# GpSimd multiplies chunks 4 to 7 of each block output by the spread root, in a two-layer diffusion trunk step

## The chip, the core and the metric

One core of one Trainium2 chip. The metric is device time in microseconds (us) of one execution, the median of several. Engines are called TensorE (PE in the profile, its weight loads PEld), VectorE (DVE), ScalarE (ACT), GpSimd (POOL) and SyncE (SP).

## The reference

Two layers (DEPTH = 2) over 128 context tokens and 512 latent tokens, 1024 channels, all in float32. Cut to what matters here:

```
def trunk_layer(x, mod, lp, row, col, ctx):
    sh1, sc1, g1, sh2, sc2, g2 = jnp.split(mod[:, None, :], 6, axis=-1)
    h = rmsnorm(x, lp['pre_mix_g']) * (1.0 + sc1) + sh1
    mix, c_kv, k_pe = token_mixing(h, lp, row, col, ctx)
    x = x + g1 * rmsnorm(mix, lp['post_mix_g'])
    h = rmsnorm(x, lp['pre_ffn_g']) * (1.0 + sc2) + sh2
    x = x + g2 * rmsnorm(conv_ffn(h, lp), lp['post_ffn_g'])
    return x, c_kv, k_pe
...
    mod_lat = jax.nn.silu(c) @ ada_w[l] + ada_b[l]
```

`token_mixing` is one input projection, four branches (attention, convolution, gated chunks, pooling), a gated merge and an output projection; `conv_ffn` is an up projection, a depthwise convolution with a gate, and a down projection.

## The kernel before

Activations lie with channels on the 128 partitions: `x`, `h` and the block output `yb` are 8 chunks of 128 channels x 640 tokens (DC = 8, TOK = 640). Every float32 product is made of three products of fp32r parts (hi*hi, hi*lo, lo*hi). Weights come in blocks of 128x512 through a ring of four slots: SyncE loads `w_raw`, GpSimd splits it into `w_hi` (L499) and `w_lo` (L503, a TENSOR_TENSOR of two SBUF inputs), TensorE multiplies (L570, `product`). VectorE, ScalarE and GpSimd each run a program of their own, in the order in which it is written, with semaphores between them; an outer loop over the layers is a hardware loop (`Fori`) on every engine.

A layer has these stages: p1 (input projection), attention and branches, merge, out, **gap2**, up, down, **tail**. At gap2 and at the tail the block output gets normalised and added to `x`, and the next `h` is made:

- TensorE sums squares over the partitions (L632, L652). VectorE makes the inverse roots of the output and, from it, of the new `x` (`output_norms`, `inverse_root`, some 30 instructions on 128x5), and puts each on diagonals (`diagonals`, L1464). TensorE spreads them to all partitions (`spread`, L640 and L641), ScalarE copies them to SBUF (`keep_inv_rms`, L1048): first `inv_rms` (its buffer is `sq_sum`), then the next root (`inv_next` or `inv_up`).
- VectorE then goes through the chunks (`next_h`): `update_x` multiplies a chunk of `yb` by `inv_rms` (L1540) and adds it to `x` (L1542); `hx` is `x` times gain and next root (L1567); ScalarE makes `h_hi` (L1059), VectorE `h_lo` (L1577). Updates run two chunks ahead.
- TensorE's first group of the next stage (`first_group`, L589) takes chunk after chunk: 24 matmuls for each, as soon as its `h_lo` is there. GpSimd has split the first four blocks of the stage before the gap and next splits a block when TensorE has used a slot.

Before layer 0 there is no block output: `yb` is cleared (L1615) and the same `next_h` runs with it. Ahead of it stands the preamble: the first 16 tiles of the conditioning weights come in four loads (`ada_pre`); of each load's four tiles TensorE takes two (L664) and VectorE two (L1516, L1518), whose sums over partitions TensorE makes later (L677); between them the squares of `x` are summed (L1446 on VectorE, L670 on TensorE).

In the down stage the gated activations `act` are split into parts just ahead of TensorE: `hi_part` on ScalarE (L1394), `lo_part` on VectorE (L1992), into two buffers each, by turns; TensorE's chunks are L983, and L1002 for the last ones. The parts of chunks 0 and 1 are made in the middle of the last up step (of 11). TensorE's down chunk 0 writes all four PSUM sets, one after another, and each must first be given back by ScalarE's copies of the last up step (L1360 to L1362, `up_x`).

Of the kernel before, what the change touches and what calls it, by code (L numbers as in the profile page):

```python
# [29 lines left out]
DEPTH = 2  # L30
# [35 lines left out]
SLOTS = 4  # L66
# [78 lines left out]
NSUM, NDIAG, NINV = 6, 6, 4  # L145
LAST4 = FFC - SLOTS
# [20 lines left out]
def trunk_kernel(nc, x_in, cond_in, w_ada, w_lin, w_merge, w_pair, params_in, tables_in, ctx_ckv, ctx_kpe, const_in,  # L167
                 y_out, ckv_out, kpe_out):
    with ExitStack() as ctx:
# [179 lines left out]
        x_new = sem("x_new")  # L349
        x_summed = sem("x_summed")  # L350
# [133 lines left out]
        def _(pool):  # L484
# [31 lines left out]
            with pool.Fori(0, DEPTH) as L:  # L516

                for s in range(SLOTS):
                    split(L, "p1", 0, 0, s, TILES, 1)
                split_linear(L, "p1", P1_BLOCKS // SLOTS, 1)  # L520
# [24 lines left out]
                split_linear(L, "up", UP_BLOCKS // SLOTS)  # L545
                split_linear(L, "down", DOWN_BLOCKS // SLOTS)


        @block.tensor
        def _(pe):  # L550
# [115 lines left out]

            pe.wait_ge(set_empty[3], 1)
# [5 lines left out]
            for i in range(ADA_LOADS):  # L673
                pe.wait_ge(ada_pre_summed, i + 1)
                for n, t in enumerate(pre_tiles(i)[1]):
                    for g in range(2):
                        last = pe.matmul(ps[:, 0, 2 * t + g:2 * t + g + 1], ada_pre_part[:, i, g, n, :], ones[:, 0:1], start=True, stop=True)  # L677
            last.then_inc(set_full[0], 1)
            with pe.Fori(0, DEPTH) as L:
# [346 lines left out]
        def _(ac):  # L1026
# [81 lines left out]
            with ac.Fori(0, DEPTH) as L:  # L1108
# [273 lines left out]
                def hi_part(n, k, i=0):  # L1382

                    if isinstance(i, int) and n in (FFC + 2, FFC + 3, 2 * FFC - 1):

                        ac.wait_ge(w_used[(n - 4) % SLOTS], ring_round(L, "down", (n - 4) // SLOTS + 2))
                    elif n >= 2 and n not in (FFC, FFC + 1, 2 * FFC - 3, 2 * FFC - 2):

                        ac.wait_ge(w_used[(n - 2) % SLOTS], ring_round(L, "down", (n - 2) // SLOTS + 2) + i)
# [4 lines left out]
                    ac.activation(a_part_of(n, True), src, ACT.Copy).then_inc(a_part, 1)  # L1394
# [18 lines left out]
                for k in range(3, 2 + SLOTS):  # L1413
                    hi_part(k, k)
# [21 lines left out]
        def _(dv):  # L1436
# [119 lines left out]
            def next_h(L, n, n_inv, hx, inv):  # L1556

                dv.wait_ge(inv_ready, n_inv - 1)
                update_x(0)
                dv.drain()  # L1560
                update_x(1)
                dv.drain()
                dv.wait_ge(inv_ready, n_inv)
                for c in range(DC + 1):
# [50 lines left out]
            dv.memset(yb[:, :, :], 0.0)  # L1615
# [27 lines left out]
            with dv.Fori(0, DEPTH) as L:  # L1643
# [311 lines left out]
                def up_step(i, last_step=False, trio=None, before=0):  # L1955
                    for q in range(2):
# [19 lines left out]
                        if last_step and q == 1:  # L1976
                            lo_part(2, 2)
# [10 lines left out]
                def lo_part(n, k, i=0):  # L1988
# [3 lines left out]
                    dv.tensor_tensor(a_part_of(n, False), src, a_part_of(n, True), ALU.subtract).then_inc(a_ready, 1)  # L1992
# [9 lines left out]
                for k in range(3, 2 + SLOTS):  # L2002
                    lo_part(k, k)
# [186 lines left out]
```

## Time and profile before

| | us |
|---|---|
| median of 3 runs (lowest, highest) | 2522.38 (2520.93, 2524.18) |
| the profiled execution | 2520.67 |
| its span, first to last instruction | 2518.9 |
| TensorE busy in the span | 2322.6 (92%) |
| VectorE busy | 1760.6 (70%) |
| GpSimd busy | 1419.6 (56%) |

The profile is of one execution. Stretches of it are given in us from the span's start.

### The profile page before, as it was taken

To read this page: it belongs to the slowest core of one execution; us is meant where nothing else is said; L and a number is where in the kernel's file an instruction comes from. 1 tells how busy PE (TensorE), PEld (TensorE's weight loads), DVE (VectorE), ACT (ScalarE), POOL (GpSimd) and SP (SyncE) were. 2 spreads that over 40 slices of the span, in tenths; PEclk is the share of its full clock that TensorE was granted. 3 is DMA by queue.
4 is the path that set the end of the run, shared out by engine and by line. 5 is a ranking of instruction groups with operands and counts; after the bars stand their busy time and mean duration, and the time that the engine had idled before them with its cause. 6 is when DMAs were issued, how large, how long until landed. Compare 5 with 4: busy or idle time off the path is not lost.

```text
span 2518.9 us, 43714 instructions
## 1 busy us (share of the span) xinstructions
PE 2322.6 (92%) x14742; PEld 2194.3 (87%) x14742; DVE 1760.6 (70%) x2240; ACT 626.6 (25%) x1181; POOL 1419.6 (56%) x1326
## 2 busy tenths in 40 slices
PE   6799899999988999999969889999999699999996
PEld 5796569999987999999959756899999699999985
DVE  7768775445489888866684886653556888888566
ACT  1213351111132323233221235311012222232232
POOL 1458655555554666655435777355556366665551
PEclk9999999999998999999979999999999799999997
DMA  6120103433421333322213101234334133332221
GB/s 227 52 67 14 38 18 113 124 99 117 127 88 47 122 96 124 96 67 67 70 29 93 35 12 32 74 116 127 98 119 126 38 97 121 100 102 82 75 64 53
DMA packets 100401, 212.06 MB, mean 84 GB/s; under 512 B 10176, under 2 KB 17728, under 8 KB 100288
## 3 DMA queue, kind: packets, MB, share of 16 engines
q1 hardware_dynamic: 83584, 148.97, 19.9%
q10 hardware_dynamic: 16704, 61.64, 6.9%
q8 instruction: 63, 1.03, 0.2%
q14 instruction: 50, 0.41, 0.1%
HBM read 207.66 MB, written 2.92 MB: 84 GB/s over the span
## 4 chain that ended last, share of the span: by engine, by line
PE 47%; DVE 21%; DVEq 18%; issue 6%; ACT 5%; DMA 2%; ACTq 1%; POOL 0%; SPq 0%; POOLq 0%
PE ps L570 27%; PE ps L983 9%; DVEq L1975 4%; DVEq L1521 4%; DVE ada_part L1518 4%; DVEq L1973 3%; PE ps L762 2%; PE ps L589 2%; DVE up_y L1970 2%; PE ps L846 2%; DVE sq_sum L1446 2%; DVE x L1542 1%; DVEq L1507 1%; DVE yb L1540 1%; ACT up_y L1374 1%
## 5 line engine op out<-in xcount | busy, mean ns | idle before, releaser
L499 POOL TENSOR_SCALAR w_hi<-w_raw 128x512 fp32r<-128x512 f32 x552 | 384.4, 696 | 911.3 <-PE ps L570 302.6
L503 POOL TENSOR_TENSOR w_lo<-w_raw,w_hi 128x512 fp32r<-128x512 f32 (+2 forms) x576 | 780.0, 1356 | 83.1 <-issue 5.0
L570 PE MATMUL ps<-h_hi,w_hi 128*128 128x320 f32 x2688 | 618.3, 311 | 3.1 <-POOL w_lo L503 3.1
L570 PE MATMUL ps<-h_lo,w_hi 128*128 128x320 f32 x2688 | 614.0, 310 | 0.0
L570 PE MATMUL ps<-h_hi,w_lo 128*128 128x320 f32 x2688 | 613.7, 310 | 0.0
L570 PEld LDWEIGHTS ps<-h_hi,w_hi 128*128 128x128 f32 x2688 | 449.7, 188 | 5.3 <-POOL w_lo L503 2.8
L570 PEld LDWEIGHTS ps<-h_lo,w_hi 128*128 128x128 f32 x2688 | 450.7, 188 | 0.0
L570 PEld LDWEIGHTS ps<-h_hi,w_lo 128*128 128x128 f32 x2688 | 450.6, 188 | 0.0
L1518 DVE SCALAR_TENSOR_TENSOR ada_part<-ada_raw,cond,ada_part 128x384 f32<-128x384 f32 x448 | 365.1, 855 | 17.1
L1970 DVE SCALAR_TENSOR_TENSOR up_y<-up_x,par,up_y 128x644 f32<-128x644 f32 x176 | 220.7, 1293 | 41.2 <-ACT up_y L1374 34.5
L1992 DVE TENSOR_TENSOR a_lo<-act,a_hi 128x640 fp32r<-128x640 f32 x80 | 127.8, 1601 | 108.4 <-ACT a_hi L1394 105.6
L1913 DVE SCALAR_TENSOR_TENSOR mtmp<-gate_t,ps 128x640 f32<-128x640 f32 x48 | 39.2, 817 | 173.5 <-ACT gate_t L1306 134.7
L983 PE MATMUL ps<-a_hi,w_hi 128*128 128x320 f32 x576 | 134.9, 316 | 16.8 <-DVE a_lo L1992 16.8
L1306 ACT ACTIVATE gate_t<-ps,half_gate 128x640 f32<-128x640 f32 x64 | 51.1, 798 | 332.3 <-PE ps L570 328.9
L983 PE MATMUL ps<-a_lo,w_hi 128*128 128x320 f32 x576 | 133.6, 314 | 0.0
L983 PE MATMUL ps<-a_hi,w_lo 128*128 128x320 f32 x576 | 133.4, 313 | 0.0
L1380 ACT ACTIVATE up_t<-up_y 128x644 f32<-128x644 f32 x44 | 32.7, 743 | 395.4 <-DVE up_y L1970 395.4
L983 PEld LDWEIGHTS ps<-a_hi,w_hi 128*128 128x128 f32 x576 | 98.3, 192 | 19.4 <-issue 10.7
L1394 ACT ACTIVATE a_hi<-act 128x640 fp32r (+1 forms) x80 | 58.9, 739 | 216.8 <-PE ps L983 216.4
L530 POOL TENSOR_TENSOR conv_acc<-conv_acc,conv_tmp 128x655 f32<-128x655 f32 x60 | 103.1, 1718 | 8.8
L589 PE MATMUL ps<-h_hi,w_hi 128*128 128x320 f32 x256 | 63.1, 329 | 46.4 <-DVE h_lo L1577 46.4
L983 PEld LDWEIGHTS ps<-a_lo,w_hi 128*128 128x128 f32 x576 | 98.7, 192 | 0.0
(288 smaller groups left out, 3795.3 us busy)
## 6 DMA issues: line engine op xcount, KB each, us to landing
w_raw<-in_w_lin_dram SPq DMA_DIRECT2D x360, 256.0 KB, 2.6
ada_raw<-in_w_ada_dram ACTq DMA_DIRECT2D x32, 1536.0 KB, 6.5
w_raw<-in_w_merge_dram SPq DMA_DIRECT2D x144, 256.0 KB, 2.7
ada_pre<-in_w_ada_dram ACTq DMA_DIRECT2D x4, 2048.0 KB, 18.8
w_raw<-in_w_merge_dram SPq DMA_DIRECT2D x48, 128.0 KB, 2.0
pw<-in_w_pair_dram SPq DMA_DIRECT2D x8, 640.0 KB, 3.8
x<-in_x_dram ACTq DMA_DIRECT2D x8, 320.0 KB, 14.7
out_y_dram<-x SPq DMA_DIRECT2D x8, 320.0 KB, 2.2
```

Of the source, the lines that this page charges most:

```text
L499: pool.tensor_scalar(w_hi[:, s, 0:n * P], raw, 1.0, 0.0, ALU.mult, ALU.add)
L503: last = pool.tensor_tensor(w_lo[:, s, part], w_raw[:, s, part], w_hi[:, s, part], ALU.subtract)
L530: pool.tensor_tensor(conv_acc[:, 0, 0:CLEN], conv_acc[:, 0, 0:CLEN], dst, ALU.add)
L570: last = pe.matmul(ps[:, 2 * s + j, 0:HALF], w, a[:, j * HALF:(j + 1) * HALF], start=(k == 0 and i == 0), stop=(k == total - 1 and i == 2))
L589: last = pe.matmul(ps[:, 2 * s + j, 0:HALF], w, a[:, j * HALF:(j + 1) * HALF], start=(k == 0 and i == 0), stop=(k == DC - 1 and i == 2))
L983: last = pe.matmul(ps[:, 2 * s + j, 0:HALF], w, a[:, j * HALF:(j + 1) * HALF], start=(start and i == 0), stop=(stop and i == 2))
L1518: last = dv.scalar_tensor_tensor(out=acc[:, g, 0:n, :], in0=w, scalar=cond[:, k, g:g + 1], in1=acc[:, g, 0:n, :], op0=ALU.mult, op1=ALU.add)
L1521: dv.drain()
L1970: last = dv.scalar_tensor_tensor(out=up_y[:, j, :], in0=up_x[:, j, 1 + tap:1 + tap + CONV_TOK], scalar=col("ffn_dw", v, tap), in1=up_y[:, ...
L1973: dv.drain()
L1975: dv.drain()
L1992: dv.tensor_tensor(a_part_of(n, False), src, a_part_of(n, True), ALU.subtract).then_inc(a_ready, 1)
```

## The change

GpSimd multiplies chunks 4 to 7 of `yb` by `inv_rms` (`scale_later`), four times in all: in gap2 of both layers, between the layers, and at the end. VectorE keeps chunks 0 to 3 and for the others waits for `y_scaled`. GpSimd does it between the split of the next stage's first four blocks and the rest of its splits.

Other edits come with it. The loop over the layers is written out on VectorE and GpSimd. At layer 0 no update runs and `yb` isn't cleared. TensorE takes all four tiles of the fourth conditioning load, the column sums of the first load stand ahead of the sums of squares, and VectorE sums the squares right after three loads. After the last layer the root of the new `x` is not made. Two more buffers serve down chunks 2 and 3, the parts of chunks 0 and 1 are made at the start of the last up step, and those of 2 and 3 in its middle.

```diff
@@
+LATER = 4
@@
-            spare = (FFC, FFC + 1, 2 * FFC - 3, 2 * FFC - 2)
+            spare = (2, 3, FFC, FFC + 1, 2 * FFC - 3, 2 * FFC - 2)
@@
-            return t[0::2], t[1::2]
+            return (t, t[0:0]) if i == ADA_LOADS - 1 else (t[0::2], t[1::2])
@@
-            with pool.Fori(0, DEPTH) as L:
+            def scale_later(n, n_inv):
+
+                pool.wait_ge(inv_ready, n_inv)
+                for c in range(LATER, DC):
+                    pool.tensor_tensor(yb[:, c, :], yb[:, c, :], inv_rms[:, :], ALU.mult).then_inc(y_scaled, 1)
+
+            for L in range(DEPTH):
 
                 for s in range(SLOTS):
                     split(L, "p1", 0, 0, s, TILES, 1)
+                if L > 0:
+                    scale_later(2 * L - 1, L * NINV + 1)
                 split_linear(L, "p1", P1_BLOCKS // SLOTS, 1)
@@
-                split_linear(L, "up", UP_BLOCKS // SLOTS)
+                for s in range(SLOTS):
+                    split(L, "up", 0, 0, s, TILES)
+                scale_later(2 * L, L * NINV + 3)
+                split_linear(L, "up", UP_BLOCKS // SLOTS, 1)
                 split_linear(L, "down", DOWN_BLOCKS // SLOTS)
+            scale_later(2 * DEPTH - 1, DEPTH * NINV + 1)
@@
+            columns(0)
             pe.wait_ge(set_empty[3], 1)
             pe.wait_ge(x_summed, 1)
...
-            for i in range(ADA_LOADS):
...
+            for i in range(1, ADA_LOADS - 1):
+                last = columns(i)
             last.then_inc(set_full[0], 1)
@@
-                        if last and j == 3:
-
-                            hi_part(0, 0)
-                            hi_part(1, 1)
+                        if last and j % 2 == 0:
+
+                            hi_part(j, j)
+                            hi_part(j + 1, j + 1)
                         ac.wait_ge(set_full[j], set_use(L, "up", j, 1) + i)
@@
+                if dst_next is None:
+                    dv.sem_inc(set_empty[3], 1)
+                    return
                 dv.tensor_tensor(nw_a, ps[:, 6, NBLK:2 * NBLK], rstd, ALU.mult)
@@
-            def update_x(c):
-
-                dv.tensor_tensor(yb[:, c, :], yb[:, c, :], inv_rms[:, :], ALU.mult)
-                dv.drain()
+            def update_x(c, n):
+
+                if c < LATER:
+                    dv.tensor_tensor(yb[:, c, :], yb[:, c, :], inv_rms[:, :], ALU.mult)
+                    dv.drain()
+                else:
+                    dv.wait_ge(y_scaled, n * (DC - LATER) + c - LATER + 1)
                 return dv.tensor_tensor(x[:, c, :], x[:, c, :], yb[:, c, :], ALU.add)
@@
-                    if c + 2 < DC:
-                        update_x(c + 2)
+                    if n > 0 and c + 2 < DC:
+                        update_x(c + 2, n - 1)
                         dv.drain()
@@
-            dv.memset(yb[:, :, :], 0.0)
@@
-            for i in range(ADA_LOADS):
+            for i in range(ADA_LOADS - 1):
                 dv.wait_ge(ada_pre_loaded[i], 16)
-                if i == ADA_LOADS - 1:
-                    for c in range(DC):
-                        add_square(sq_sum, c % 2, 0, SQ_PRE + c)
-                    dv.sem_inc(x_summed, 1)
...
+            for c in range(DC):
+                add_square(sq_sum, c % 2, 0, SQ_PRE + c)
+            dv.sem_inc(x_summed, 1)
@@
-            with dv.Fori(0, DEPTH) as L:
+            for L in range(DEPTH):
@@
-                        if last_step and q == 1:
-                            lo_part(0, 0)
-                            lo_part(1, 1)
+                        if last_step:
+                            lo_part(2 * q, 2 * q)
+                            lo_part(2 * q + 1, 2 * q + 1)
```

GpSimd, where the second layer begins: before, this is the start of the loop's body, which both layers run (the rows are the last of the four first blocks and the first block after them).

```order
L499 TENSOR_SCALAR w_hi<-w_raw 128x512
L503 TENSOR_TENSOR w_lo<-w_raw,w_hi 128x128 x4
L509 UNCONDITIONAL_BRANCH
L509 ISA
L499 TENSOR_SCALAR w_hi<-w_raw 128x512
L503 TENSOR_TENSOR w_lo<-w_raw,w_hi 128x512
```

The same place of the second layer in the change (`yb` is the block output, `sq_sum` the buffer of `inv_rms`):

```order
L501 TENSOR_SCALAR w_hi<-w_raw 128x512
L505 TENSOR_TENSOR w_lo<-w_raw,w_hi 128x128 x4
L522 TENSOR_TENSOR yb<-yb,sq_sum 128x640 x4
L511 UNCONDITIONAL_BRANCH
L511 ISA
L501 TENSOR_SCALAR w_hi<-w_raw 128x512
```

The four multiplications stand between the blocks that are split ahead and the inner loop that splits the rest; in gap2 they stand alike.

VectorE, before the first `h` of layer 0 and of every layer, before (the updates of chunks 0 and 1, then `hx` of chunk 0):

```order
L1552 SCALAR_TENSOR_TENSOR mod_a<-mod,par 128x16
L1553 COPY mod_b<-mod 128x16
L1558 ISA
L1540 TENSOR_TENSOR yb<-yb,sq_sum 128x640
L1542 TENSOR_TENSOR x<-x,yb 128x640
L1540 TENSOR_TENSOR yb<-yb,sq_sum 128x640
L1542 TENSOR_TENSOR x<-x,yb 128x640
L1563 REGISTER_ALU
L1567 SCALAR_TENSOR_TENSOR hx<-x,mod_a,inv_next 128x128
```

The same place of layer 0 in the change:

```order
L1578 SCALAR_TENSOR_TENSOR mod_a<-mod,par 128x16
L1579 COPY mod_b<-mod 128x16
L1594 SCALAR_TENSOR_TENSOR hx<-x,mod_a,inv_next 128x128
L1594 SCALAR_TENSOR_TENSOR hx<-x,mod_a,inv_next 128x512
L1594 SCALAR_TENSOR_TENSOR hx<-x,mod_a,inv_next 128x128
L1594 SCALAR_TENSOR_TENSOR hx<-x,mod_a,inv_next 128x512
L1604 SCALAR_TENSOR_TENSOR h_lo<-hx,mod_b,h_hi 128x128
```

The updates are gone from layer 0, and with them a register instruction ahead of a wait.

VectorE in the last up step, before (`up_y` is the convolution, `up_t` and `act` the gate, `a_lo` the parts for the down stage):

```order
L1970 SCALAR_TENSOR_TENSOR up_y<-up_x,par,up_y 128x644 x4
L1978 REGISTER_ALU
L1979 SCALAR_TENSOR_TENSOR up_t<-up_t,up_y 128x644
L1984 SCALAR_TENSOR_TENSOR act<-up_t,up_y 128x128
L1984 SCALAR_TENSOR_TENSOR act<-up_t,up_y 128x512
L1990 ISA
L1992 TENSOR_TENSOR a_lo<-act,a_hi 128x640
```

The same step in the change:

```order
L2018 TENSOR_TENSOR a_lo<-act,a_hi 128x640 x2
L1995 SCALAR_TENSOR_TENSOR up_y<-up_x,par,up_y 128x644 x4
L2004 SCALAR_TENSOR_TENSOR up_t<-up_t,up_y 128x644
L2009 SCALAR_TENSOR_TENSOR act<-up_t,up_y 128x128
L2009 SCALAR_TENSOR_TENSOR act<-up_t,up_y 128x512
L2018 TENSOR_TENSOR b_lo<-act,b_hi 128x640 x2
L1995 SCALAR_TENSOR_TENSOR up_y<-up_x,par,up_y 128x644 x4
```

Two low parts moved ahead of the step's first convolution, and two more came to where those stood.

## Rows read from the trace of the kernel before

**Rows 1.** The page: busy time of each engine (share of the span).

```profile
PE 2322.6 (92%) x14742; PEld 2194.3 (87%) x14742; DVE 1760.6 (70%) x2240; ACT 626.6 (25%) x1181; POOL 1419.6 (56%) x1326
```

**Rows 2.** TensorE's waits in 0-110, 675-830, 1260-1340 us: total, times, longest.

```profile
PE ps L589 <- DVE h_lo L1577: 11.3, 4, 8.4
...
PE ps L589 <- DVE h_lo L1577: 10.0, 3, 7.8
...
PE ps L589 <- DVE h_lo L1577: 14.3, 4, 10.9
```

**Rows 3.** Timeline, preamble and first group: start, us, engine, line [idle before <-releaser].

```profile
15.74 27.43 PE L664 MATMUL ps<-cond,ada_pre 128*128 128x2 f32 x128 [15.74 <-DMA ada_pre<-in_w_ada_dram]
49.70 2.26 PE L670 MATMUL ps<-const,sq_sum 128*128 128x1 f32 x10 [6.52 <-DVEq L1447]
51.82 7.04 PE L677 MATMUL ps<-const,ada_pre_part 128*128 128x1 f32 x32
57.03 0.59 DVE L1635 MEMSET sq_sum<- 128x640 f32 x1
...
63.85 0.77 ACT L1048 ACTIVATE inv_next<-ps 128x128 f32<-128x128 f32 x2 [4.75 <-PE ps L641]
65.65 1.02 DVE L1567 SCALAR_TENSOR_TENSOR hx<-x,mod_a,inv_next 128x128 f32<-128x128 f32 x2 [0.17 <-issue]
72.22 0.90 PE L589 MATMUL ps<-h_hi,w_hi 128*128 128x320 f32 x2 [8.40 <-DVE h_lo L1577]
...
97.03 1.01 DVE L1577 SCALAR_TENSOR_TENSOR h_lo<-hx,mod_b,h_hi 128x128 fp32r<-128x128 f32 x2 [0.16 <-ACT h_hi L1059]
107.48 0.56 PE L570 MATMUL ps<-h_hi,w_hi 128*128 128x320 f32 x2 [1.51 <-POOL w_lo L503]
```

**Rows 4.** VectorE beside GpSimd: timeline of two places; one group by form.

```profile
781.47 1.81 POOL L503 TENSOR_TENSOR w_lo<-w_raw,w_hi 128x512 fp32r<-128x512 f32 x1
782.05 1.91 DVE L1540 TENSOR_TENSOR yb<-yb,sq_sum 128x640 f32<-128x640 f32 x1
...
1272.44 1.70 POOL L503 TENSOR_TENSOR w_lo<-w_raw,w_hi 128x128 fp32r<-128x128 f32 x4
1272.99 0.34 DVE L1458 SCALAR_TENSOR_TENSOR small<-small 128x5 f32<-128x5 f32 x1
...
L538 POOL TENSOR_TENSOR conv_acc<-conv_acc,conv_tmp 128x655 f32<-128x655 f32 x36 | 56.8, 1578 | 5.3
```

**Rows 5.** Timeline, gap2 of layer 0.

```profile
754.38 0.77 ACT L1048 ACTIVATE sq_sum<-ps 128x128 f32<-128x128 f32 x2 [11.63 <-PE ps L641]
756.07 0.82 DVE L1464 TENSOR_TENSOR diag_up<-const,small 128x640 f32<-128x640 f32 x1
767.24 0.87 PE L589 MATMUL ps<-h_hi,w_hi 128*128 128x320 f32 x2 [7.79 <-DVE h_lo L1577]
```

**Rows 6.** Timeline, between the layers, VectorE.

```profile
1283.27 0.18 DVE L1646 TENSOR_SCALAR half_gate<-par 128x32 f32<-128x32 f32 x1 [2.36 <-issue]
```

**Rows 7.** Timeline, from up to down in layer 0.

```profile
1086.04 5.89 DVE L1970 SCALAR_TENSOR_TENSOR up_y<-up_x,par,up_y 128x644 f32<-128x644 f32 x4 [0.97 <-ACT up_y L1374]
1095.69 0.26 ACT L1360 ACTIVATE up_x<-ps 128x128 f32<-128x128 f32 x1
1097.25 0.90 PE L983 MATMUL ps<-a_hi,w_hi 128*128 128x320 f32 x2 [5.12 <-DVE a_lo L1992]
```

**Rows 8.** Busy by stretch: length, PE PEld DVE ACT POOL (instructions), clock, DMA, GB/s.

```profile
1097.30:1101.00 3.70, 3.70 (x14) 3.70 (x15) 3.62 (x5) 0.25 (x1) 0.00 (x0) 0.50 0.21 71
...
1110.00:1150.00 40.00, 40.00 (x275) 40.00 (x274) 18.37 (x12) 8.38 (x12) 22.50 (x23) 1.00 0.25 73
```

**Rows 9.** Timeline, the end.

```profile
2499.76 0.77 ACT L1048 ACTIVATE sq_sum<-ps 128x128 f32<-128x128 f32 x2 [9.10 <-PE ps L641]
2501.83 0.82 DVE L1540 TENSOR_TENSOR yb<-yb,sq_sum 128x640 f32<-128x640 f32 x1
...
2515.44 0.82 DVE L1542 TENSOR_TENSOR x<-x,yb 128x640 f32<-128x640 f32 x1
```

More of the change, by code:

```diff
@@ L349, in trunk_kernel @@
         x_new = sem("x_new")
+        y_scaled = sem("y_scaled")
         x_summed = sem("x_summed")
@@ L665, in _, with columns @@
                                          start=(k == 0), stop=(k == DC - 1))
+            def columns(i):
+                pe.wait_ge(ada_pre_summed, i + 1)
+                for n, t in enumerate(pre_tiles(i)[1]):
+                    for g in range(2):
+                        last = pe.matmul(ps[:, 0, 2 * t + g:2 * t + g + 1], ada_pre_part[:, i, g, n, :], ones[:, 0:1], start=True, stop=True)
+                return last
+            columns(0)
             pe.wait_ge(set_empty[3], 1)
@@ L671, in _ @@
             last.then_inc(set_full[3], 1)
-            for i in range(ADA_LOADS):
[L674 to L677, printed above, removed]
+            for i in range(1, ADA_LOADS - 1):
+                last = columns(i)
             last.then_inc(set_full[0], 1)
@@ L1012, in _ @@
                         down_chunk(q, c0 + k, (c0 + k) // SLOTS, (c0 + k) % SLOTS, c0 + k, k == 0, False)
-                    with pe.Fori(0, (FFC - 6) // SLOTS) as i:
+                    for k in range(2, 6):
+                        down_chunk(q, c0 + k, (c0 + k) // SLOTS, (c0 + k) % SLOTS, c0 + k, False, False)
+                    with pe.Fori(1, (FFC - 6) // SLOTS) as i:
                         for k in range(2, 6):
-                            down_chunk(q, i * SLOTS + (c0 + k), i + (c0 + k) // SLOTS, (c0 + k) % SLOTS, c0 + k, False, False)
+                            down_chunk(q, i * SLOTS + (c0 + k), i + (c0 + k) // SLOTS, (c0 + k) % SLOTS, c0 + k + SLOTS, False, False)
                     if q == 0:
@@ L1382, in hi_part @@
                 def hi_part(n, k, i=0):
-                    if isinstance(i, int) and n in (FFC + 2, FFC + 3, 2 * FFC - 1):
+                    if isinstance(i, int) and n in (4, 5, FFC + 2, FFC + 3, 2 * FFC - 1):
                         ac.wait_ge(w_used[(n - 4) % SLOTS], ring_round(L, "down", (n - 4) // SLOTS + 2))
-                    elif n >= 2 and n not in (FFC, FFC + 1, 2 * FFC - 3, 2 * FFC - 2):
+                    elif (n >= 4 or not isinstance(i, int)) and n not in (FFC, FFC + 1, 2 * FFC - 3, 2 * FFC - 2):
                         ac.wait_ge(w_used[(n - 2) % SLOTS], ring_round(L, "down", (n - 2) // SLOTS + 2) + i)
@@ L1411, in outputs @@
                             square_of_scaled(DC // 2 + s, down_sq2, L * 2 * DC + DC + DC // 2 + s)
-                for k in range(3, 2 + SLOTS):
-                    hi_part(k, k)
+                hi_part(5, 5)
                 with ac.Fori(1, (FFC - 2) // SLOTS) as i:
@@ L1556, in next_h @@
             def next_h(L, n, n_inv, hx, inv):
[L1558 to L1562, printed above, removed]
+                if n > 0:
+                    dv.wait_ge(inv_ready, n_inv - 1)
+                    update_x(0, n - 1)
+                    dv.drain()
+                    update_x(1, n - 1)
+                    dv.drain()
                 dv.wait_ge(inv_ready, n_inv)
@@ L1976, in up_step @@
                         if last_step and q == 1:
-                            lo_part(2, 2)
+                            lo_part(4, 4)
                         dv.wait_ge(up_tanh, L * FFC + (q + 1) + i * 2)
@@ L1999, in _ @@
                 up_step(FFC // 2 - 1, last_step=True)
-                for k in range(3, 2 + SLOTS):
-                    lo_part(k, k)
+                lo_part(5, 5)
                 with dv.Fori(1, (FFC - 2) // SLOTS - 1) as i:
@@ L2036, in _ @@
                 dv.sem_inc(sum_ready, 1)
-                output_norms(L, "tail", diag, diag_next)
+                output_norms(L, "tail", diag, diag_next if L < DEPTH - 1 else None)
             dv.wait_ge(inv_ready, DEPTH * NINV + 1)
             for c in range(DC):
-                update_x(c).then_inc(x_new, 1)
+                update_x(c, 2 * DEPTH - 1).then_inc(x_new, 1)
                 dv.drain()
```

7 lines of the change are left out of this document (4 added, 3 removed).

## The prediction

> **What bounds the kernel now.** I read the page's busy times first, then TensorE's waits, then the timelines of the places that the diff touches. TensorE is busy for 92% of the span [rows 1]; about 196 us are left in which it isn't. Inside the long stages it hardly ever waits, so an edit there costs or gives nothing, unless it stops TensorE. What the change can move are the short stretches in which TensorE stands and VectorE works alone: the preamble, the gaps between stages, the start of the down stage, and the end. In the gaps it waits for the first `h_lo` once and long (8.4, 7.8 and 10.9 us in the three stretches shown), and then some more, for single chunks: 2.9, 2.2 and 3.4 us, the totals less the longest [rows 2]. So a gap is worth two numbers: when the first `h_lo` is there, and whether VectorE keeps ahead of TensorE afterwards.
>
> **The preamble and layer 0's first group.** TensorE's 64 conditioning products take 27.43 us, 0.43 each, without a pause from 15.74 [rows 3], so the fourth load was there when it was wanted. 80 of them end at 15.74 + 34.3 = 50.0. The first load's column sums are a quarter of 7.04, 1.8, and the sums of squares take 2.26: they end at 54.0, against 51.96 before. VectorE, though, could not use them before 57.03, since it was summing the fourth load; now it is free and goes on at 54.1, 2.9 earlier. From there to `inv_next` nothing changes: 60.9 for 63.85 [rows 3]. `hx` of chunk 0 then came at 65.65, after two updates that ended later than the root; without them it follows the root directly, at 61.8. Between `hx` and TensorE's start lay 6.57 us [rows 3], of which two more updates take 3.6 (four instructions of 0.82 [rows 9] with 0.08 between): TensorE starts at about 65.0 in place of 72.22. Its group ran until 107.48 - 1.51 = 105.97, 33.75 us of which 2.9 were waits [rows 2, 3]; without updates VectorE needs some 2.1 us a chunk, at most 3.6 beside GpSimd's splits, and TensorE 3.5, so these go: it ends at 65.0 + 30.85 = 95.9. The next weights are only fetched once the last `h_lo` is made; that took 107.48 - 98.04 = 9.4 us. The last chunk is done between 80 and 90, so the next stage starts between 95.9 and 99.5. That is -11.6 to -8 against 107.48. I take -11.6, as the middle (85 + 9.4) doesn't reach TensorE's own end. The DMAs and the arrival of `x` stay where they were. The removed clearing of `yb` lay beside the wait for the first load: nothing.
>
> **GpSimd's multiplies in gap2.** The trace has no GpSimd multiply of 640 columns; the nearest is its two-input instruction of 655, 1.58 us [rows 4]. VectorE's takes 0.82. GpSimd is idle there, so its own time is free; what isn't is VectorE's. A VectorE multiply that started at 782.05 during a GpSimd instruction (781.47 to 783.28) took 1.91 us and ended 0.68 after it [rows 4]: it stood for 1.09. Even 128x5 instructions, at home some 0.17 long, take 0.34 beside back-to-back GpSimd instructions of 0.425 [rows 4]: one of VectorE's for each of GpSimd's. By these rows four multiplies cost VectorE between 4 x 1.09 = 4.4 and 4 x 1.58 = 6.3 us. The Trainium skill ("SBUF — State Buffer", section "Who interferes with whom") says that a VectorE instruction with two SBUF inputs and a GpSimd instruction that reads SBUF exclude each other for the whole instruction. The row at 782.05 agrees; the rule's strictest reading is the upper end, and with it in all gaps the whole sum would come out 4 us higher.
>
> In gap2 `inv_rms` is there at 755.15; VectorE is then in its last tiny instructions ahead of `diag_up` at 756.07 [rows 5]. GpSimd's four start at about 755.3, each letting one of these through, so the diagonals come some 5.4 us later, and with them the second root, `hx` and `h_lo`: TensorE starts at 772.6 instead of 767.24 [rows 5]. The saved multiplies (four of 0.9) lie later, in the updates that run two chunks ahead; they give VectorE back its lead, so the 2.2 us of later waits go [rows 2]. Net +3.2 in each layer, +6.4 in all; bounds +2.2 and +4.1 each. GpSimd's next splits wait for TensorE's first chunk and aren't delayed; behind the multiplies nothing is due.
>
> **Between the layers** the same +5.4 at the start, 3.4 of later waits gone [rows 2], and VectorE's loop is no longer closed: the 2.36 us before `half_gate`, in which it waited for nothing that the profile shows [rows 6], go. Net -0.4; bounds -1.4 and +0.5.
>
> **The end.** The updates started at 2501.83 after the second root; without it they start when the copy is done, 2500.6 [rows 9]: -1.2. Four multiplies less: -3.6. Four times GpSimd's company: +4.4 to +6.3. About 0 (-0.4 to +1.5).
>
> **The down stage.** TensorE finished up at 1097.25 - 5.12 = 1092.13 and waited for the low part of chunk 0 [rows 7]; then it ran at half clock, 14 matmuls in 3.70 us against 275 in 40 later [rows 8], so that the 24 of chunk 0 ended near 1103. With the parts ready, two of four PSUM sets can be written at once (12 matmuls, 1.8 us). But set 2 must be copied out first, and that waits for the convolution that ended at 1091.93 [rows 7]. Two low parts now stand ahead of it on VectorE and two high parts on ScalarE, and two more high parts ahead of the copy. I put these at 2.0 and 1.35 us together (instructions of 0.8 to 1.9 and of 0.7). Set 2 is free at about 1096.9, set 3 at 1098.9, some 2.3 after its old time, the end of the copies that began at 1095.69 [rows 7]. So the wait isn't removed but split: 3.0 and 1.1 us with six matmuls between. Chunk 0 ends near 1100 if the clock stays, near 1101.5 if it drops again. I take -2.3 a layer, -4.6; bounds -1.4 and -3.5 each.
>
> **Waits with constants.** With the layer loop written out, VectorE computes fewer semaphore values. Such waits show as 0.17 us ahead of an instruction [rows 3]. Some lie on the path in attention: -1.0, between 0 and -4.
>
> **Sum.** -11.6 + 6.4 - 0.4 + 0 - 4.6 - 1.0 = -11.2. The profiled execution took 2520.67, so 2509.5 like it. The median of the runs lies 1.7 above: 2511. With every bound at its best -20 (2502), at its worst -0.6 (2522). Its own range is 2504 to 2517. A measurement of this kernel can tell about 0.2% from no change, that is 5 us.
>
> **Rivals.** (1) *Given back.* The late weights hold the preamble's gain at 8, the down wait only changes its reason, and each gap pays 6.3: -0.6, about 2522. For it: VectorE has two-input instructions without end in the gaps. Against: the preamble's gain rests on instructions that are simply gone. (2) *GpSimd nearly free.* If its multiplies meet VectorE's waits and cost half, 2.7 a gap, gap2 gives +0.5 each, the layers' border -3.1, the end -2.1: with the -17.2 of preamble, down and constants the sum is -21.4, about 2501, less if they cost nothing. For it: VectorE waits for TensorE's spread and ScalarE's copies in the gap. Against: at 755.3 it has instructions ready for the next 12 us. (3) *Slower: long GpSimd instructions.* GpSimd's multiplies run 2.3 us each, as its most contended splits might, and VectorE stands for all of it: 9.2 a gap, so +7.0 twice, +3.4 between the layers, +4.4 at the end. That is +21.8 against the same -17.2: +4.6, about 2527. It decides from about 2.3 us an instruction; against it stands the 1.58 of rows 4.
>
> **Chances.** Forecast (2504 to 2517) 0.62; rival 1 (2517 to 2527) 0.18; rival 2 (below 2504) 0.14; rival 3 0.06. The range reaches into rivals 1 and 2, 2500 to 2519. Faster by over 0.2% means below 2517: 0.76; within 0.2%: 0.18; slower: 0.06.
>
> **What would show it.** Right: TensorE's first chunk of layer 0 at 65 and its next stage by 97 to 100; the first `h_lo` of gap2 later by 4.4 to 6.3 us, with single waits gone after it; no pause before `half_gate`; TensorE's 5.1 us at down replaced by two shorter waits for ScalarE's copies; GpSimd's multiplies at 1.6 to 2.1 us. Wrong: if the fourth load comes after 36 us, TensorE's conditioning products end later than 50 and the preamble's gain shrinks; if the multiplies are longer than 2.1, or GpSimd starts them only after VectorE's diagonals, the gaps go the other way.

## The result, and where the time went

The changed kernel takes 2493.63 us (median of 4 runs, 2492.0 to 2494.14) beside 2522.06 for the kernel before (4 runs): ratio 0.9885, 95% interval 0.9868 to 0.9902, 28 us faster. The forecast was 2511 with 2500 to 2519: the direction was right, the size was not. The profiled execution took 2494.14, its span is 2492.3, 26.6 less than before.

To see where, I took the same TensorE instruction in both traces at each border between stages (the sums of squares, the first product of a group, and so on) and subtracted the starts. Each stage's share, in us (minus is a gain); "head" ends, and "between" the layers too, with the first product behind the first group; "mixing" goes from there to the sums of gap2 (p1 to out), "gap2" to the first product behind its group, "up, down" to the tail's sums:

| | head | mixing 0 | gap2 0 | up, down 0 | between | mixing 1 | gap2 1 | up, down 1 | end | sum |
|---|---|---|---|---|---|---|---|---|---|---|
| changed | -13.9 | -0.6 | +2.2 | -5.8 | -2.8 | -1.5 | +1.9 | -5.9 | -0.2 | -26.6 |
| forecast | -11.6 | * | +3.2 | -2.3 | -0.4 | * | +3.2 | -2.3 | 0 | -11.2 |

(* -1.0 for waits with constants, wherever they lie.) Every term came out on the favourable side of its forecast, and down the most.

**Head**, TensorE's timeline (start, duration, line, tiles, idle time before):

```profile
48.96 1.84 PE L685 MATMUL ps<-const,ada_pre_part 128*128 128x1 f32 x8
50.66 2.27 PE L692 MATMUL ps<-const,sq_sum 128*128 128x1 f32 x10
57.43 0.80 PE L654 MATMUL ps<-diag_next,const 128*128 128x128 f32 x2 [1.08 <-DVE diag_next L1484]
63.94 0.63 PE L603 MATMUL ps<-h_hi,w_hi 128*128 128x320 f32 x1 [4.00 <-DVE h_lo L1604]
...
93.58 0.46 PE L584 MATMUL ps<-h_hi,w_hi 128*128 128x320 f32 x2
```

and the waits of that stretch, 50 to 110 us (total, times, longest):

```profile
PE ps L603 <- DVE h_lo L1604: 4.0, 1, 4.0
PE ps L654 <- DVE diag_next L1484: 1.1, 1, 1.1
```

The wait of 8.4 [rows 2] is 4.0, the three single waits are gone, and the next stage starts at 93.58 where it was 107.48 [rows 3].

**Gap2 of layer 0**, GpSimd's timeline, then VectorE's:

```profile
740.74 7.20 POOL L522 TENSOR_TENSOR yb<-yb,sq_sum 128x640 f32<-128x640 f32 x4 [12.45 <-ACT sq_sum L1069]
```

```profile
740.74 0.17 DVE L1478 SCALAR_TENSOR_TENSOR small<-small 128x5 f32<-128x5 f32 x1
740.98 1.34 DVE L1480 SCALAR_TENSOR_TENSOR small<-small 128x5 f32<-128x5 f32 x1
742.40 2.07 DVE L1484 TENSOR_TENSOR diag_up<-const,small 128x640 f32<-128x640 f32 x1
744.40 2.15 DVE L1564 TENSOR_TENSOR yb<-yb,sq_sum 128x640 f32<-128x640 f32 x1
746.62 2.00 DVE L1568 TENSOR_TENSOR x<-x,yb 128x640 f32<-128x640 f32 x1
748.70 0.82 DVE L1564 TENSOR_TENSOR yb<-yb,sq_sum 128x640 f32<-128x640 f32 x1
```

Four GpSimd multiplies of 1.80 us, and exactly four VectorE instructions beside them are 1.2 to 1.3 us too long (0.17 became 1.34, 0.82 became 2.0 to 2.15); the fifth, at 748.70, is its own length again. From the sums to TensorE's first product it is 26.35 us (730.99 to 757.34), 21.77 before (745.47 to 767.24 [rows 5]): 4.6 later. TensorE, before, then in the change:

```profile
745.47 2.27 PE L632 MATMUL ps<-const,sq_sum 128*128 128x1 f32 x10 [5.47 <-DVEq L1447]
```

```profile
730.99 2.26 PE L646 MATMUL ps<-const,sq_sum 128*128 128x1 f32 x10 [5.37 <-DVEq L1467]
...
757.34 0.87 PE L603 MATMUL ps<-h_hi,w_hi 128*128 128x320 f32 x2 [10.31 <-DVE h_lo L1604]
```

In return TensorE waits only once:

```profile
PE ps L603 <- DVE h_lo L1604: 10.3, 1, 10.3
```

(waits from 710 to 830 us). The 2.2 us of later waits [rows 2] are gone, so 2.2 of the 4.6 stay.

**Between the layers** VectorE's pause of 2.36 [rows 6] is gone, but the same four hold-ups have come, three of them shown here:

```profile
1263.15 1.42 DVE L1480 SCALAR_TENSOR_TENSOR small<-small 128x5 f32<-128x5 f32 x1
1264.64 2.07 DVE L1484 TENSOR_TENSOR diag_next<-const,small 128x640 f32<-128x640 f32 x1
1266.64 1.51 DVE L1671 TENSOR_SCALAR half_gate<-par 128x32 f32<-128x32 f32 x1
```

**Down of layer 0**, TensorE, with the windows view of the stretch behind the second wait (its columns: busy time of the engines, granted clock, DMA share, GB/s):

```profile
1079.23 0.45 PE L1002 MATMUL ps<-a_hi,w_hi 128*128 128x320 f32 x2
...
1082.68 0.56 PE L1002 MATMUL ps<-a_hi,w_hi 128*128 128x320 f32 x2 [1.53 <-ACTq L1385]
...
1084.51 0.90 PE L1002 MATMUL ps<-a_hi,w_hi 128*128 128x320 f32 x2 [0.68 <-ACTq L1385]
1085.20 0.74 PE L1002 MATMUL ps<-a_lo,w_hi 128*128 128x320 f32 x2
```

```profile
1084.50:1087.70 3.20, 3.19 (x12) 3.20 (x13) 2.13 (x3) 1.66 (x2) 1.99 (x2) 0.51 0.25 68
```

TensorE goes from up to down without a pause. The wait of 5.12 [rows 7] has become 1.53 and 0.68, and half clock lasts 3.2 us, where all 24 matmuls of chunk 0 ran at it in the kernel before:

```profile
1097.25:1103.60 6.35, 6.35 (x24) 6.35 (x25) 3.90 (x5) 0.30 (x1) 0.00 (x0) 0.52 0.12 41
```

The copies that give the sets back wait for a convolution that ends 0.5 us after up's last product (0.2 before it in the kernel before [rows 7]):

```profile
1074.56 5.29 DVE L1995 SCALAR_TENSOR_TENSOR up_y<-up_x,par,up_y 128x644 f32<-128x644 f32 x4 [0.34 <-ACT up_y L1395]
```

More is gained later in the stage, at a wait that the change left as it was, 2.08 us for `a_lo`. In the kernel before TensorE runs at half clock behind it:

```profile
1174.06 0.56 PE L1002 MATMUL ps<-a_hi,w_hi 128*128 128x320 f32 x2 [2.08 <-DVE a_lo L1992]
1175.10:1178.20 3.10, 3.10 (x13) 3.10 (x12) 1.21 (x2) 1.69 (x4) 0.00 (x0) 0.50 0.17 63
```

In the changed kernel it keeps its full clock:

```profile
1157.25 0.56 PE L1021 MATMUL ps<-a_hi,w_hi 128*128 128x320 f32 x2 [2.08 <-DVE a_lo L2018]
1157.25:1161.70 4.45, 4.45 (x30) 4.45 (x31) 2.24 (x3) 3.07 (x8) 0.00 (x0) 1.00 0.23 63
```

**End**, GpSimd and VectorE:

```profile
2474.29 8.38 POOL L522 TENSOR_TENSOR yb<-yb,sq_sum 128x640 f32<-128x640 f32 x4 [24.27 <-ACT sq_sum L1069]
```

```profile
2475.15 2.00 DVE L1568 TENSOR_TENSOR x<-x,yb 128x640 f32<-128x640 f32 x1
2477.24 1.98 DVE L1564 TENSOR_TENSOR yb<-yb,sq_sum 128x640 f32<-128x640 f32 x1
```

The updates start 9.2 us after the sums (2465.04 to 2474.25), 10.5 before, and take 15.5 us in place of 14.4 to the end of the last.

### The profile page after: what moved, and what is told of

It reads as the page before. It is cut to its first block, busy times and chain, and to the rows that moved or that the text cites. A ratio compares the mean times of both kernels' runs of the same rounds, so it can differ in the third digit from the quotient of the medians.

```text
span 2492.3 us, 43310 instructions
## 1 busy us (share of the span) xinstructions
PE 2321.6 (93%) x14766; PEld 2195.9 (88%) x14766; DVE 1740.5 (70%) x2175; ACT 625.4 (25%) x1181; POOL 1449.6 (58%) x1342
## 4 chain that ended last, share of the span: by engine, by line
PE 51%; DVE 20%; DVEq 16%; ACT 6%; issue 5%; DMA 2%; ACTq 1%; POOL 0%; POOLq 0%; SPq 0%
PE ps L584 27%; PE ps L1002 8%; PE ps L603 4%; DVEq L2000 4%; DVEq L1544 4%; DVE ada_part L1541 4%; DVEq L1998 3%; PE ps L781 2%; DVE up_y L1995 2%; PE ps L865 2%; DVE sq_sum L1466 1%; DVEq L1530 1%; DVE x L1568 1%; ACT up_y L1395 1%; PE ps L1021 1%
## 5 line engine op out<-in xcount | busy, mean ns | idle before, releaser
L2018 DVE TENSOR_TENSOR a_lo<-act,a_hi 128x640 fp32r<-128x640 f32 x76 | 122.1, 1611 | 101.5 <-ACT a_hi L1415 99.2
L1002 PE MATMUL ps<-a_hi,w_hi 128*128 128x320 f32 x544 | 126.6, 314 | 12.1 <-DVE a_lo L2018 7.5
L1002 PE MATMUL ps<-a_lo,w_hi 128*128 128x320 f32 x544 | 125.1, 311 | 0.0
L1002 PE MATMUL ps<-a_hi,w_lo 128*128 128x320 f32 x544 | 124.7, 310 | 0.0
L1002 PEld LDWEIGHTS ps<-a_hi,w_hi 128*128 128x128 f32 x544 | 91.5, 190 | 15.8 <-DVE a_lo L2018 10.3
L1002 PEld LDWEIGHTS ps<-a_lo,w_hi 128*128 128x128 f32 x544 | 92.1, 190 | 0.0
## 6 DMA issues: line engine op xcount, KB each, us to landing
x<-in_x_dram ACTq DMA_DIRECT2D x8, 320.0 KB, 15.4
```

The lines of the kernel that those rows point to most:

```text
L1002: last = pe.matmul(ps[:, 2 * s + j, 0:HALF], w, a[:, j * HALF:(j + 1) * HALF], start=(start and i == 0), stop=(stop and i == 2))
L2018: dv.tensor_tensor(a_part_of(m, False), src, a_part_of(m, True), ALU.subtract).then_inc(a_ready, 1)
```

## The experiments

Medians are set beside runs of the kernel before on the same chip. The share of each stage is worked out as above. The mixing stages are not steady: the changed kernel itself shows -0.6 in the first of them in one profile and +1.5 in another, so some 2 us of any sum there aren't the edits'. Nor is a gap: of the first group's 192 matmuls behind it, 10 to 25 run at half clock in one profile or another, each some 0.12 us longer. By that the changed kernel's gap2 of layer 0 is +2.2 in its first profile (22 of them) and +1.4 in the next (15).

| | before | this | ratio, 95% interval | head | gap2 0, 1 | up, down 0, 1 | between | end |
|---|---|---|---|---|---|---|---|---|
| all_on_vectore | 2520.71 | 2488.24 | 0.9868 (0.9853, 0.9883) | -13.6 | -0.4, -0.7 | -6.7, -6.4 | -4.0 | -1.3 |
| two_on_gpsimd | 2520.71 | 2490.27 | 0.9878 (0.9863, 0.9894) | -13.2 | -0.1, -0.7 | -6.2, -6.3 | -2.9 | -0.7 |
| down_alone | 2520.71 | 2512.54 | 0.9965 (0.9952, 0.9979) | -0.2 | +0.4, -0.4 | -6.4, -6.0 | 0 | 0 |
| loop_alone | 2520.71 | 2514.56 | 0.9975 (0.9966, 0.9984) | -0.7 | -0.6, -0.9 | +0.7, 0 | -3.1 | -0.2 |
| early_parts | 2521.46 | 2519.16 | 0.9987 (0.9978, 0.9996) | +0.8 | 0, 0 | -0.4, -0.1 | 0 | -0.2 |
| head_alone | 2521.46 | 2500.85 | 0.9916 (0.9903, 0.993) | -14.0 | -0.7, -1.2 | +0.1, +0.5 | -4.3 | +0.3 |
| two_late | 2521.46 | 2490.37 | 0.9874 (0.9859, 0.9889) | -13.5 | +0.5, 0 | -6.4, -5.8 | -2.5 | -0.7 |
| after_second_root | 2521.46 | 2492.4 | 0.9886 (0.9871, 0.9901) | -12.8 | +1.3, +0.4 | -6.7, -5.8 | -3.0 | +0.3 |
| title_alone | 2520.95 | 2519.99 | 0.9994 (0.9985, 1.0003) | +0.4 | +1.0, +0.7 | -0.4, -0.5 | -1.7 | +1.1 |
| fourth_alone | 2520.95 | 2515.53 | 0.9976 (0.9966, 0.9985) | -5.0 | +0.4, 0 | +0.1, -0.3 | -1.4 | +0.4 |
| changed_again | 2520.95 | 2492.61 | 0.9888 (0.9872, 0.9903) | -13.4 | +1.4, +2.0 | -6.7, -5.9 | -2.8 | -0.2 |
| h_lo_first | 2520.95 | 2486.85 | 0.9865 (0.985, 0.988) | -12.6 | -0.6, -1.3 | -5.2, -4.6 | -4.0 | -1.3 |

### GpSimd's multiplies

VectorE multiplies all chunks (all_on_vectore), or with LATER = 6 all but two (two_on_gpsimd); changed_again is the changed kernel itself:

```diff
-LATER = 4
+LATER = 8
```

> The changed kernel with LATER = 8: VectorE multiplies all eight chunks, GpSimd none; everything else stays. Times are to be set beside the changed kernel's 2493.6 us. Theory (GpSimd's multiplies cost more than they give): in the changed trace the four of them lengthen VectorE's instructions beside them by 4.6 to 5.1 us ahead of the first h_lo in each gap and the end by 1.0; what they save is single waits later in the group, 2.2 to 3.4 us a gap before the change. So TensorE's first group starts some 4.7 us earlier in each of the three gaps, 2 to 3 us of waits inside the group come back, and the time falls by 5 to 8 us, to 2486 to 2489. Forecast as made (+3.2 twice, +2.0, +1.2 for GpSimd's part): 9.6 us less, 2484. Rival (the gain that was not forecast comes from GpSimd's share of the work): later waits of 5 us or more a gap come back, and the time is 2494 to 2500.

> The changed kernel with LATER = 6: GpSimd multiplies chunks 6 and 7 alone. Theory: cost and gain go with the number of multiplies, so half of the step to all on VectorE: first h_lo 2.3 us earlier in each gap than in the changed kernel, 2490 to 2491. Rival: the last two chunks are the ones whose multiplies meet GpSimd's splits on VectorE, so two give all that four give and cost half: 2486 to 2489, at or below the kernel with all on VectorE.

> The changed kernel itself, beside the other kernels on one chip: 2492 to 2494, 4 to 6 us above the kernel with all multiplies on VectorE (2488.2).

Without GpSimd's help the kernel is faster: 2488.24 beside 2493.63, and 2492.61 for the changed kernel in a run of its own. Each less the kernel before beside it, that is 4.0 to 4.1 us, and the single runs don't overlap (2487.81 to 2490.26 beside 2492.0 to 2494.84). By stages the four multiplies cost 2.7 in each gap2, 1.3 between the layers and 1.1 at the end, 7.7 in all; the unsteady mixing stages hide the difference, so the cost is known only as 4 to 8 us. TensorE's waits in gap2 of layer 0 (710 to 830 us), all on VectorE:

```profile
PE ps L603 <- DVE h_lo L1604: 10.0, 3, 7.8
```

Two on GpSimd, the same stretch:

```profile
PE ps L603 <- DVE h_lo L1604: 7.8, 1, 7.8
PE ps L646 <- DVEq L1467: 5.4, 1, 5.4
PE ps L654 <- DVE diag_up L1484: 4.7, 1, 4.7
```

The start and the later waits trade against each other. Two multiplies delay `diag_up` by 2.5 (4.7 for 2.2) and save the 2.2 of later waits: neither won nor lost. The third and fourth delay the start by as much again and have nothing left to save. The time, 2490.27, lies halfway, where the theory had it, but not by its reason: the cost doesn't go with the number. In gap2 two multiplies are as good as none; they lose 1.1 us between the layers and 0.5 at the end.

Starting GpSimd later:

```diff
-                    scale_later(2 * L - 1, L * NINV + 1)
+                    scale_later(2 * L - 1, L * NINV + 2)
...
-                scale_later(2 * L, L * NINV + 3)
+                scale_later(2 * L, L * NINV + 4)
```

> The changed kernel, but in the gaps GpSimd starts its four multiplies when the second root is spread, not the first; at the end as changed. Theory (each multiply holds up one VectorE instruction by 1.2 us wherever it falls): the second spread comes as early as with all on VectorE, but hx, updates and the first h_lo behind it take 4 to 5 us longer, so TensorE's first group starts where it does in the changed kernel: 2493 to 2495. Rival (the cost is in the chain of tiny instructions ahead of the second root, which VectorE's longer instructions don't share): the start comes 3 us or more earlier than in the changed kernel, 2485 to 2488.

2492.4: the theory, if just below its range. The second spread comes early, and the cost then falls on `hx` and the updates; VectorE, then TensorE:

```profile
746.58 3.53 DVE L1594 SCALAR_TENSOR_TENSOR hx_up<-x,mod_a,inv_up 128x128 f32<-128x128 f32 x2
750.04 2.15 DVE L1564 TENSOR_TENSOR yb<-yb,sq_sum 128x640 f32<-128x640 f32 x1
752.27 1.99 DVE L1568 TENSOR_TENSOR x<-x,yb 128x640 f32<-128x640 f32 x1
```

```profile
743.12 0.79 PE L654 MATMUL ps<-diag_up,const 128*128 128x128 f32 x2 [2.23 <-DVE diag_up L1484]
...
758.26 0.61 PE L603 MATMUL ps<-h_hi,w_hi 128*128 128x320 f32 x1 [12.64 <-DVE h_lo L1604]
```

The spread waits 2.2 in place of 4.7 (changed), the group 12.6 in place of 10.3. Later still, behind the first `h_lo`, with two multiplies and none at the end:

```diff
                 pool.wait_ge(inv_ready, n_inv)
+                pool.wait_ge(h_ready, (n + 1) * DC + 1)
```

> The changed kernel, but GpSimd multiplies chunks 6 and 7 alone, only after the first h_lo of the gap is made, and none at the end. With two multiplies right after the first root the group began 2.1 us later and the later waits (2.2 us) went: nothing won, nothing lost against all on VectorE. Theory (a multiply costs VectorE 1.2 us wherever VectorE is busy, and it is busy until the group's last chunks): the group starts as with all on VectorE, 11.5 us earlier than before in gap2 of layer 0, and the cost shows as waits for chunks 1 and 2, up to 2 us, against waits for the late chunks saved: 2487 to 2489, no difference to all on VectorE beyond 1 us. Rival (behind TensorE's first chunk, which runs at half clock, VectorE has time to spare): start early and no waits in the group, 2 us less a gap, 2483.

2490.37, no better than all on VectorE, above the theory's range, and the rival is out. The start is as early as with all on VectorE (21.4 us behind the sums), the group 1 us longer (34.4 for 33.4), with four waits in gap2 of layer 0:

```profile
PE ps L603 <- DVE h_lo L1604: 10.3, 4, 7.8
```

The multiplies on the kernel before (with both layer loops written out, and layer 0's empty updates on VectorE):

```diff
+                if c < LATER or n < 0:
                     dv.tensor_tensor(yb[:, c, :], yb[:, c, :], inv_rms[:, :], ALU.mult)
...
+                    dv.wait_ge(y_scaled, n * (DC - LATER) + c - LATER + 1)
```

> The kernel before with GpSimd's four multiplies in the gaps and at the end, and with VectorE's and GpSimd's loops over the layers written out, which they need; layer 0's empty updates, preamble, down stage and the second root at the end as before. Writing out VectorE's loop alone gave 6.0 us (2514.6 beside 2520.7). Theory (the multiplies cost 2.7 in each gap2, 1.2 between the layers, 1.0 at the end: 7.6): the loop's gain is eaten, 2521 to 2523, no change against before. Forecast as made for GpSimd's part (9.6): 2524. Rival (the multiplies pay where VectorE is later and slower than in the changed kernel): 2514 or less.

No difference to before (0.9985 to 1.0003; 2519.99, 1 us below the theory's range): the loop's 6 us are eaten. Against loop_alone the multiplies cost 1.6, 1.4, 1.6 and 1.4 by stages, 6.0 in all, and 5.2 by the two medians, each less its own before. GpSimd's own written-out loop is in this; no run has it alone.

The order on VectorE, all multiplies there:

```diff
-                    if n > 0 and c + 2 < DC:
-                        update_x(c + 2, n - 1)
-                        dv.drain()
                     if c >= 1:
...
                         last.then_inc(h_ready, 1)
+                    if n > 0 and c + 2 < DC:
+                        update_x(c + 2, n - 1)
+                        dv.drain()
```

> The changed kernel with all multiplies on VectorE (2488.2) and, in the gaps, the order of VectorE's work on a chunk changed: hx, then h_lo of the chunk before, and only then the update two chunks ahead. Theory (the start of the group decides, and VectorE's distance from chunk to chunk stays 3.9 us): the first h_lo comes 1.8 us earlier in each of the three gaps and the group is as long as it was, so 5.4 us less, 2483. Rival (VectorE's last chunks bound the group, not the first): the waits inside the group grow by the same 1.8, 2488.

The rival held in the gaps. The first wait fell to 6.0, and the total stayed:

```profile
PE ps L603 <- DVE h_lo L1601: 10.2, 4, 6.0
```

Its time, 2486.85, can't be told from 2488.24. It is the fastest kernel of the study in name only; what beats the changed kernel is leaving the multiplies on VectorE.

### The down stage

down_alone has all of the change's edits to the parts and buffers of the stage, early_parts this alone:

```diff
-                        if last and j == 3:
+                        if last and j == 0:
                             hi_part(0, 0)
                             hi_part(1, 1)
...
-                        if last_step and q == 1:
+                        if last_step and q == 0:
                             lo_part(0, 0)
                             lo_part(1, 1)
```

> The kernel before with the edits of the down stage alone: two more buffers, parts of chunks 0 and 1 at the start of the last up step, of 2 and 3 in its middle. Theory (from the changed trace, where the stage gains 5.1 and 5.3 us): the same gain stands by itself, 2522 - 10.4 = 2511.6, and the wait for ScalarE's copies is 1.5 and 0.7 us in place of one of 5.1. Forecast as made: -2.3 a layer, 2517.4, with waits of 3.0 and 1.1. Rival (VectorE reaches the last up step earlier only because the loop over the layers is written out): between 2514 and 2519, with a wait of over 2.5 us at the second set.

> The kernel before with the parts of down chunks 0 and 1 made at the start of the last up step in place of its middle; no further buffers, chunks 2 and 3 as before. The whole set of down edits gave 6.3 and 6.0 us in the two layers (trace of that kernel). Theory: the gain is that TensorE starts down at once and that its pause is short enough for the clock to come back sooner, and that is the doing of the early parts: 4 to 5 us a layer, the rest (later waits for a_lo) needs the buffers; 2520.7 - 9 = 2512. Rival: without the buffers the parts of chunk 2 come late as soon as chunk 0 starts earlier, and the waits move to chunks 1 and 2: 1 to 2 us a layer, 2517 to 2519. Forecast as made: 2.3 a layer by the early parts alone, 2516.

down_alone gains 6.4 and 6.0 in the two up and down stages, with waits of 1.54 and 0.68; its median shows 8.2 of these 12.4, since its mixing stages were 4.0 longer in the profile. early_parts gains nothing there in its profile. It starts down 5.3 us earlier as well, and loses all of it by the end of chunk 2; TensorE, its window, and VectorE:

```profile
1106.10 0.90 PE L983 MATMUL ps<-a_hi,w_hi 128*128 128x320 f32 x2 [3.35 <-DVE a_lo L1992]
```

```profile
1106.10:1112.50 6.40, 6.40 (x24) 6.40 (x25) 2.32 (x4) 0.00 (x0) 0.00 (x0) 0.52 0.16 44
```

```profile
1099.08 5.16 DVE L1970 SCALAR_TENSOR_TENSOR up_y<-up_x,par,up_y 128x644 f32<-128x644 f32 x4 [1.78 <-ACT up_y L1374]
1104.40 1.65 DVE L1992 TENSOR_TENSOR a_lo<-act,a_hi 128x640 fp32r<-128x640 f32 x1 [0.16 <-issue]
```

`a_hi` of chunk 2 has to wait until TensorE gives its buffer back (chunk 0), and its low part then stands behind the last convolution of up, 5.16 us. The pause brings 6.4 us of half clock, as before. The extra buffers let chunks 2 and 3 be split ahead of that convolution. Without them the early parts are worth 2.3 us by the medians, as the rival said (2517 to 2519; 2519.16). Its 11 runs reach from 2512.17 to 2522.37 and the profiled one is among the slowest, so where the faster ones gained isn't shown.

### The loop and the head

```diff
-            with dv.Fori(0, DEPTH) as L:
+            for L in range(DEPTH):
```

> The kernel before with VectorE's loop over the layers written out, nothing else. Theory (from the changed trace): the 2.4 us before half_gate go, and attention, up and the groups after the gaps lose waits whose values VectorE had to compute, 3 to 5 us together: 2522 - 6 = 2516, between 2514 and 2517. Forecast as made: -2.4 and -1.0, 2518.6. Rival (these waits are hidden, and the pause only changes its reason): 2521 to 2522.

6.15 us: 3.1 between the layers (the pause of 2.36 and 0.7 more), the rest as small waits in the head, both gap2 stages and mixing.

The preamble's edits, all with that loop, or only those of the fourth load (`pre_tiles`, `columns`, the squares after three loads):

```diff
-            dv.memset(yb[:, :, :], 0.0)
...
+                    if n > 0 and c + 2 < DC:
```

> The kernel before with the preamble's edits (no update and no clearing at layer 0, the fourth load to TensorE, the column sums of the first load ahead) and, since they need it, VectorE's layer loop written out, which alone gave 6.0 us. GpSimd multiplies nothing; down and end as before. Theory: parts add up, first group from 64 on and the next stage at 93.6 to 94, 13.5 us, with the loop 19.5: 2501. Forecast as made (11.6 and 3.4): 2505.7. Rival (a late fourth load or late weights take the head's gain back by the first attention stage): -8 for the head, 2506.7 or more.

> The kernel before, but TensorE takes all four tiles of the fourth conditioning load, the column sums of the first load stand ahead of the sums of squares, and VectorE sums the squares after three loads. The empty updates at layer 0 stay. Theory: the root comes 3.9 us earlier, and since the updates follow it on VectorE, so do hx and the first group; the next stage starts 4 us earlier and the rest of the head's 14 us belongs to the updates: 2517. Forecast as made: 2.9 earlier, 2518. Rival (the updates wait for something else, the arrival of x or the clearing): the first group starts where it did, 2521.

head_alone gives the changed kernel's head whole, -14.0; less the loop's 0.7 there and fourth_alone's 5.0, the updates are worth 8.3. The later stages keep it, and 2500.85 is the theory's 2501. fourth_alone is 1.5 us below its theory; of that, 1.4 lie between the layers, where it has no edit; why isn't shown.

By the medians, the parts nearly add up: -20.6 (head_alone, with VectorE's loop), -8.2 (down_alone) and some -1.3 for the root that is no longer made at the end (all_on_vectore) are -30.1, beside -32.5 for all of them together in all_on_vectore. The multiplies take 4.0 of that back.

## Why the prediction was wrong

**The step that failed** is the down stage, "Set 2 is free at about 1096.9 ... I take -2.3 a layer". It measured -5.3 and -5.5 (up's end to the tail's sums), 6.1 of the 15.4 us that the sum was short of. Three things were mis-sized. The parts moved ahead of the convolution were charged to it in full, 2.0 us; VectorE had been idle for 0.97 ahead of it [rows 7], 0.34 now, and the convolution ran 5.29 in place of 5.89, so it ended only 0.7 later against up's end, and the waits were 1.53 and 0.68, not 3.0 and 1.1. Half clock at the stage's start, 6.35 us before, lasted 3.2, and in down_alone it didn't come; the forecast counted that as 1.5 us at best, between its two ends for chunk 0. Chunk 0 ended 4.6 us earlier against up's end in layer 0, where the forecast had 1.5 to 3.

And the forecast ended at chunk 0. Counted from up's end, the changed kernel is 4.0 and 3.4 us ahead at the start of chunk 2 in the two layers; 1.3 and 2.0 came behind it, most of them at the wait of 2.08: the 13 matmuls at half clock there cost some 1.6 us (an estimate: 0.27 from one to the next, 0.15 at full clock). In the six kernels without all of the down edits half clock followed that wait in both layers, 12 times of 12; in the eight profiles with them, 2 times of 16. Why the clock then stays isn't shown. Of the further buffers the forecast had no term; early_parts shows that nearly the whole gain hangs on them.

**Head**, -11.6 forecast, -13.9 measured. The steps held, their sizes were small. The products began 0.9 earlier (14.83; 14.8 to 15.6 in the other kernels, so 15.74 was a late one), VectorE went on 3.9 earlier, not 2.9, and TensorE's first group lost 3.9 us for 2.9 of waits: each of the three waits cost some 0.25 more than the idle time that the view shows, and half clock at the group's start ended some 0.3 us sooner. The late weights held nothing back.

**Gap2**, +3.2 forecast, +2.2 and +1.9 measured, at its lower bound and just under it. The mechanism was right in each step: GpSimd starts when `inv_rms` is spread, VectorE stands for one instruction for each of its own, the start is 4.6 later (4.4 to 6.3 forecast), the single waits go. A multiply took 1.80. Written-out constants give back 0.4 to 0.7 of it, as all_on_vectore shows. **Between the layers**, -0.4 forecast, -2.8 measured: the start is 2.5 later (+3.0 forecast), but the group lost 4.3 (3.4 forecast) and 1.0 of a wait for GpSimd's split behind it went too. **Constants**, -1.0 forecast: the loop gives 6.0 with the pause's 2.4, so -3.6, near the bound of -4. **End**: 0 forecast, -0.2, with both its parts as worked out (-1.3 for the root, +1.1 for the updates).

Rival 2 (GpSimd nearly free) gave a time nearer to the measured one, by a reason that the trace refutes: it had the multiplies delay VectorE by 2.7 us a gap, and against all_on_vectore the first product of gap2 comes 5.0 later (26.35 for 21.39 us behind the sums). Their cost in time, 4.0 us by the medians and 7.7 by stages, was forecast as 9.6. The gain comes from the other edits; that the time is near rival 2's is luck. The bounds were too narrow because each held its own term's rows, and none held the half clock that went.

## What to carry to other kernels

Work moved from a busy engine to an idle one is only free if the two don't meet: here each GpSimd multiply cost VectorE more (1.2 us) than it saved it (0.9), and the cost came ahead of the first chunk, the saving behind it. Leave such work where it is unless the trace shows VectorE idle at that very moment; no run here had such a moment, so that it would then pay isn't shown. A gap between stages is worth the sum of its first wait and its later ones, so an edit that shortens only one of them trades it for the other. When a part is made earlier, look at the next one: its buffer and its place in the queue decide whether the gain stays.

## What the runs showed of the hardware

A GpSimd instruction with two SBUF inputs held up the VectorE instruction started beside it until about its own end, however short that one was: 0.17 became 1.34 to 1.54, 0.82 became 2.0 to 2.15, and a TENSOR_SCALAR on 128x32 with one tensor input, 0.18 in [rows 6], took 1.51. The Trainium skill ("SBUF — State Buffer", section "Who interferes with whom") says that such a pair excludes each other for the whole instruction, for two inputs in SBUF, and lists `tensor_scalar` among those that can take the shared port; all of these rows agree with it. Not every VectorE instruction is held: one with an input in PSUM kept its 0.17 beside GpSimd's splits in the changed kernel, while the next, with both inputs in SBUF, took 0.32 and 0.34:

```profile
1257.50 2.07 POOL L505 TENSOR_TENSOR w_lo<-w_raw,w_hi 128x128 fp32r<-128x128 f32 x4
```

```profile
1258.17 0.17 DVE L1503 SCALAR_TENSOR_TENSOR small<-ps,small 128x5 f32<-128x5 f32 x1
1258.46 0.32 DVE L1506 TENSOR_TENSOR small<-small 128x5 f32<-128x5 f32 x1
1258.85 0.34 DVE L1508 TENSOR_TENSOR small<-small 128x5 f32<-128x5 f32 x1
```

The same pause did not always bring half clock. Behind waits of 1.53 and 0.68 at the start of down the changed kernel ran 3.2 us at 0.51 in both layers; of the 16 such places in the eight profiles with the down edits, 4 show it and 12 don't. down_alone, behind 1.54 and 0.68, ran at 1.00:

```profile
1099.90:1104.00 4.10, 4.04 (x27) 4.04 (x28) 2.97 (x3) 1.67 (x2) 3.27 (x3) 1.00 0.17 64
```
